# The first token group of a hybrid gMLP / latent-attention layer, reordered to follow its weights

**Profiler page.** One profiled execution on the slowest core, in us unless ns is written; L12 is line 12 of the kernel. 1 busy time (PEld: TensorE's weight loads), 2 busy tenths in 40 slices (PEclk: granted clock), 3 DMA queues, 4 the chain that ended last, 5 costly groups with the idle time before them and its releaser, 6 DMA issues.

```text
span 625.1 us, 9714 instructions; the slowest of 8 cores (617.8 to 625.1 us)
## 1 busy us (share of the span) xinstructions
PE 542.5 (87%) x2730; PEld 227.1 (36%) x2780; DVE 428.6 (69%) x584; ACT 379.8 (61%) x592; POOL 72.3 (12%) x71
## 2 busy tenths in 40 slices
PE   0138969989999999999799998989999999999995
PEld 0123434434544544444233322323333333333332
DVE  2332574295466475456677999998979789797876
ACT  3124785774584674563555767666776776777653
POOL 1335300440050140330000000000000000000000
PEclk9999978789999999999899999999999999999998
DMA  8999954051121100008970334020311111020243
GB/s 229 330 298 333 313 149 122 1 146 15 19 81 55 19 0 1 2 8 127 180 193 0 102 128 139 25 88 28 134 35 69 67 69 68 1 102 34 75 157 141
DMA packets 20050, 63.76 MB, mean 102 GB/s; under 512 B 4512, under 2 KB 5408, under 8 KB 17952
## 3 DMA queue, kind: packets, MB, share of 16 engines
q1 hardware_dynamic: 15264, 57.11, 27.3%
q0 software_dynamic: 4736, 6.03, 6.9%
HBM read 58.29 MB, written 10.88 MB: 111 GB/s over the span
## 4 chain that ended last, share of the span: by engine, by line
PE 64%; DVE 11%; issue 8%; ACT 6%; DMA 6%; POOL 2%; SPq 1%; DVEq 0%; ACTq 0%; POOLq 0%
PE p_A L433 10%; PE p_O L646 9%; PE p_A L622 8%; PE p_M L697 7%; PE p_A L626 6%; PE p_O L433 5%; DVE s_accD L1283 5%; PE p_A L442 4%; DMA s_sgb<-w_ada 4%; POOL s_sga L1405 2%; PE p_M L469 2%; PE p_O L442 2%; PE p_M L670 2%; ACT s_PT L929 1%; DVE s_xn L1011 1%
## 5 line engine op out<-in xcount | busy, mean ns | idle before, releaser
L929 ACT ACTIVATE s_PT<-p_A 128x1024 bf16<-128x1024 f32 x160 | 163.5, 1023 | 89.2 <-PE p_A L626 62.0
L1283 DVE TENSOR_TENSOR s_accD<-s_accD,s_PT 128x1024 f32<-128x1024 f32 x152 | 185.7, 1222 | 19.8 <-ACT s_PT L929 9.5
L646 PE MATMUL p_O<-s_PT,s_ckv_tok 128*128 128x512 bf16 x314 | 94.8, 382 | 8.7 <-ACT s_PT L929 6.1
L622 PE MATMUL p_A<-s_QpT,s_ckvT 128*128 128x512 bf16 x309 | 93.5, 381 | 2.5 <-DVE s_aout L1243 1.7
L626 PE MATMUL p_A<-s_QrR,s_KrT 64*128 64x512 bf16 x256 | 50.1, 388 | 0.0
L1085 DVE TENSOR_REDUCE s_ss<-s_sga 128x4 f32<-128x512 f32 x20 | 13.6, 684 | 52.8 <-POOL s_sga L1405 52.8
L622 PEld LDWEIGHTS p_A<-s_QpT,s_ckvT 128*128 128x128 bf16 x320 | 31.0, 98 | 40.9 <-issue 4.5
L646 PEld LDWEIGHTS p_O<-s_PT,s_ckv_tok 128*128 128x128 bf16 x320 | 24.9, 97 | 49.5 <-issue 33.4
L455 PE MATMUL p_A<-s_sc_b,s_hT 128*128 128x2 bf16 x128 | 4.5, 165 | 35.9 <-DVE s_hT L1021 20.2
L1405 POOL TENSOR_TENSOR s_sga<-s_vt 128x512 f32<-128x512 f32 x20 | 21.7, 1083 | 109.8 <-ACT s_vt L822 109.8
L626 PEld LDWEIGHTS p_A<-s_QrR,s_KrT 64*128 64x128 bf16 x256 | 12.3, 93 | 54.9 <-issue 54.9
(11 more groups left out here) (276 smaller groups left out, 856.0 us busy)
## 6 DMA issues: line engine op xcount, KB each, us to landing
s_xres<-xs SPq DMA_DIRECT2D x15, 512.0 KB, 4.0
ys<-s_yres SPq DMA_DIRECT2D x12, 512.0 KB, 2.9
s_xin<-xs SPq DMA_DIRECT2D x8, 512.0 KB, 6.0
s_wo_st<-w_o SPq DMA_DIRECT2D x8, 512.0 KB, 4.0
s_xin<-xp SPq DMA_DIRECT2D x4, 512.0 KB, 9.2
s_QpT<-w_ada SPq DMA_DIRECT2D x2, 1024.0 KB, 11.9
s_aout<-w_ada SPq DMA_DIRECT2D x2, 1024.0 KB, 16.2
s_sgb<-w_ada SPq DMA_DIRECT2D x2, 1024.0 KB, 20.9
```

Of the source, the lines that this page charges most:

```text
L622: pe.matmul(ps[:, hh * 512:(hh + 1) * 512], lhsT=ckvT[:, k0:k0 + 128], rhs=QpT[:, q0:q0 + 512], start=True, stop=False)
L646: ins = pe.matmul(psO[:, hh * 512:(hh + 1) * 512], lhsT=ckv_tok[:, c * 128:(c + 1) * 128], rhs=PT[U % 4][:, hh * 512:(hh + 1) * 512], star ...
L929: act.activation(out=PT[U % 4][:, :], in_=psA[U % 2][:, :], func=AF.Exp).then_inc(a_exp, 1)
L1283: dve.tensor_tensor(out=ad[:, :], in0=ad[:, :], in1=PT[U % 4][:, :], op=ALU.add).then_inc(v_acc, 1)
```

**Starting point.**

| what | us |
|---|---|
| median of three runs | 627.1 |
| the profiled execution, its own time | 626.67 |
| its span, slowest core (core 4) | 625.1 |
| spans of the eight cores | 617.8 to 625.1 |
| TensorE busy, core 4 | 542.5 (87%) |
| VectorE busy | 428.6 (69%) |
| ScalarE busy | 379.8 (61%) |
| GpSimd busy | 72.3 (12%) |

**Task.**

```python
h = _rmsnorm(x, norm_g) * (1 + scale) + shift            # adaLN; scale, shift, gate from silu(cond) @ w_ada
u, v, g_a, c_q, c_kv, k_rope, g_b = _split_in(h @ w_in)
u = gelu(u); v = _rmsnorm(gelu(v), g_v)                   # per head of 128
a_out = u * (einsum('hpq,bnqhd->bnphd', w_s, v) + b_s) * silu(g_a)
q = (_rmsnorm(c_q, q_norm_g) @ w_uq); ckv = _rmsnorm(c_kv, kv_norm_g)
# latent attention: scores q.k over 128 nope dims and 64 rope dims, softmax, values from ckv
y = concatenate([a_out, attn * silu(g_b)]) @ w_o
out = _rmsnorm(x + gate * y, final_g)
```

**Modification.** Group 0's list is written anew. The projections come in the order v, u, ck, ga; the gb projection goes to the end of the list, behind the transposes for group 1. `wprep` moves from behind `u` to behind `ga`; `vr` (the scaled v) from ahead of `ga` to behind `ctq`; `xrs`, which writes group 1's rows on VectorE, from ahead of the queries to behind `mix`; the eight `ps` steps move from group 1 into group 0, ahead of `trk`. For v, u and ck TensorE opens all four banks at once and does chunks 0 to 3 for all four, then chunks 4 to 7, waiting for one half of the weights at a time (`first_group`). Both halves of ga are cast by VectorE; gb's staging moves to the area of ck; its casts stand behind `mix` on VectorE and behind the last prompt exp on ScalarE. SyncE issues w_uqr, g_v, kv_norm_g, w_uqnT and w_ukT later, rows 6 and 7 of x before gb, and gb once both halves of ck are cast. GpSimd issues the rope tables once gb's first half has landed. A pair of `ps` steps now does four matmuls over 128 rows and then four over 64 rows, alternating between the two row halves and the two banks.

```diff
     if g == 0:
-        out = [("v", 0, t) for t in range(4)] + [("u", 0, h) for h in range(4)] + [("wprep",)]
-        out += [("ck", 0, t) for t in range(4)] + [("ckr", 0), ("vr", 0), ("xsq", 1, 0), ("xsq", 1, 1)]
...
+        out = [("v", 0, t) for t in range(4)] + [("u", 0, h) for h in range(4)] + [("ck", 0, t) for t in range(4)]
+        out += [("ckr", 0), ("ga", 0, 0), ("ga", 0, 1), ("ga", 0, 2), ("ga", 0, 3), ("wprep",), ("ctq", 0), ("vr", 0)]
...
+        out += [("trk", 1, q) for q in range(4)] + [("gb", 0, h) for h in range(4)]
         return out
     out = []
-    if g == 1:
-        out += [("ps", p, c, hh) for p in range(2) for c in range(2) for hh in range(2)]
...
+            def first_group(key, n):
+
+                bank = [open_f((key, 0, i)) for i in range(4)]
+                for half in range(2):
+                    pe.wait_ge(*cast_done(key, half))
+                    for i in range(4):
+                        for kc in range(4 * half, 4 * half + 4):
+                            w = w_in[key][:, kc * n:(kc + 1) * n]
+                            h = hT[0][:, kc * 512:(kc + 1) * 512]
+                            if key == "u":
+                                ins = pe.matmul(bank[i], lhsT=w[:, i * 128:(i + 1) * 128], rhs=h, start=(kc == 0),
+                                                stop=(kc == 7))
+                            else:
+                                ins = pe.matmul(bank[i][:, 0:n], lhsT=h[:, i * 128:(i + 1) * 128], rhs=w,
+                                                start=(kc == 0), stop=(kc == 7))
+                        if half == 1:
+                            ins.then_inc(F_full, 1)
...
+                    if g == 0 and h == 0:
+                        pe.wait_ge(*fdone(("wprep", 0)))
+                        pe.wait_ge(*fdone(("wprep", 1)))
...
+                    for hh in range(2):
+                        for s in range(2):
+                            k0, q0 = tok0(0, 2 * s + c), 3 * 2048 + (2 * p + hh) * 512 + s * 256
+                            pe.matmul(bank[hh][:, s * 256:(s + 1) * 256], lhsT=ckvT[:, k0:k0 + 128],
+                                      rhs=QpT[:, q0:q0 + 256], start=(s == 0), stop=False,
+                                      skip_group_check=True)
...
-                    if g == 0 and t == 3:
+                    if g == 0 and t == 2:
                         cast("u")
...
+                    if PS_N[step] == 7:
+                        cast("gb")
...
+                    if g == 0 and t == 0:
+                        cast("ck")
                     if g == 0 and t == 3:
-                        cast("ck")
+                        cast("ga")
+                        cast("ga", 1)
...
+                    if g == 0 and t == 3:
+                        cast("gb")
...
+            sp.wait_ge(*cast_done("ck", 0))
+            sp.wait_ge(*cast_done("ck", 1))
+            load_w("gb")
```

More of the change, by code:

```diff
@@ L26 @@
 W_ORDER = ("v", "u", "ck", "ga", "gb")
+CAST_V = (("v", 0), ("u", 0), ("ck", 0), ("ga", 0), ("ga", 1), ("gb", 0))
+CAST_A = (("v", 1), ("u", 1), ("ck", 1), ("gb", 1))
 def group_plan(g):
@@ L393, in blk, with cast_done @@
             return 3 if g == 0 else g - 1
+        def cast_done(key, half):
+            if (key, half) in CAST_V:
+                return v_cast, CAST_V.index((key, half)) + 1
+            return a_cast, CAST_A.index((key, half)) + 1
         RX_N = {s: n + 1 for n, s in enumerate([s for s in PLAN_A if s[0] in ("xst", "xrs")])}
@@ L423, in need_w @@
                 if g == 0:
-                    i = W_ORDER.index(key)
-                    pe.wait_ge(v_cast, i + 1)
-                    pe.wait_ge(a_cast, i + 1)
+                    pe.wait_ge(*cast_done(key, 0))
+                    pe.wait_ge(*cast_done(key, 1))
+            def first_group(key, n):
[14 more added lines that the diff above has]
+                            ins.then_inc(F_full, 1)
             def feature_major(step, key):
@@ L493, in tensor_program @@
                             pe.wait_ge(*tdone(("trk", g, q)))
-                    token_major(step, "v", 512)
+                    if g > 0:
+                        token_major(step, "v", 512)
+                    elif step[2] == 0:
+                        first_group("v", 512)
                 elif kind == "ck":
-                    token_major(step, "ck", 448)
+                    if step[1] > 0:
+                        token_major(step, "ck", 448)
+                    elif step[2] == 0:
+                        first_group("ck", 448)
+                elif kind == "u" and step[1] == 0:
+                    if step[2] == 0:
+                        first_group("u", 512)
                 elif kind in ("u", "ga", "gb"):
@@ L551, in tensor_program @@
                     ins.then_inc(F_full, 1)
-                elif kind == "ps":
-                    _, p, c, hh = step
-                    bank = open_f(step)
+                elif kind == "ps" and step[3] == 0:
+                    _, p, c, _ = step
+                    bank = [open_f(("ps", p, c, hh)) for hh in range(2)]
                     if PS_N[step] == 0:
@@ L560, in tensor_program @@
                         pe.wait_ge(*fdone(("qr", 0, 1)))
-                    h = 2 * p + hh
-                    for s in range(2):
-                        k0 = tok0(0, 2 * s + c)
-                        q0 = 3 * 2048 + h * 512 + s * 256
-                        r0 = 3 * 1024 + p * 512 + s * 256
-                        pe.matmul(bank[:, s * 256:(s + 1) * 256], lhsT=ckvT[:, k0:k0 + 128], rhs=QpT[:, q0:q0 + 256],
-                                  start=True, stop=False)
-                        ins = pe.matmul(bank[:, s * 256:(s + 1) * 256], lhsT=KrT[hh * 64:hh * 64 + 64, k0:k0 + 128],
-                                        rhs=QrU[hh * 64:hh * 64 + 64, r0:r0 + 256], start=False, stop=True)
-                    ins.then_inc(F_full, 1)
+                    for hh in range(2):
[4 more added lines that the diff above has]
+                                      skip_group_check=True)
+                    for s in range(2):
+                        k0, r0 = tok0(0, 2 * s + c), 3 * 1024 + p * 512 + s * 256
+                        for hh in range(2):
+                            ins = pe.matmul(bank[hh][:, s * 256:(s + 1) * 256],
+                                            lhsT=KrT[hh * 64:hh * 64 + 64, k0:k0 + 128],
+                                            rhs=QrU[hh * 64:hh * 64 + 64, r0:r0 + 256], start=False, stop=(s == 1),
+                                            skip_group_check=True)
+                            if s == 1:
+                                ins.then_inc(F_full, 1)
                 elif kind == "ppv":
@@ L836, in scalar_program @@
                     bank = fbank(step)
-                    if g == 0 and t == 2:
-                        cast("ga")
                     act.wait_ge(F_full, ffull(step))
@@ L860, in scalar_program @@
                     act.activation(out=sga[h % 2][:, :], in_=fbank(step), func=AF.Silu).then_inc(fdone(step)[0], 1)
-                    if g == 0 and h == 1:
-                        cast("gb")
                 elif kind == "gb":
@@ L990, in vector_program, with cast @@
             dve.tensor_copy(out=ident_b[:], in_=idf[:, :]).then_inc(v_const, 1)
-            def cast(key):
+            def cast(key, half=0):
                 n = W_COLS[key][1]
-                dve.wait_ge(d_win[key][0], 16)
-                dve.tensor_copy(out=w_in[key][:, 0:4 * n], in_=win_st[key][0][:, 0:4 * n]).then_inc(v_cast, 1)
+                dve.wait_ge(d_win[key][half], 16)
+                dve.tensor_copy(out=w_in[key][:, half * 4 * n:(half + 1) * 4 * n],
+                                in_=win_st[key][half][:, 0:4 * n]).then_inc(v_cast, 1)
             for step in PLAN_A:
@@ L1164, in vector_program @@
                                           op=ALU.mult).then_inc(v_vn, 1)
-                    if g == 0:
-                        cast("gb")
                 elif kind == "ctk":
```

54 lines of the change are left out of this document (24 added, 30 removed).

**Predicted.** Bound by full DMA until about 83 us, then TensorE, partly at half clock, with a fixed sequence behind 115 us. Group 1's first v bank at 109.8 + 510.6 + 1.6 = 622.0, less 0.5: 621.5 us; range 617 to 626.

**After the run.** Change in run time: -1.3%.

The changed kernel takes 619.28 us in the median (618.4 to 619.6 for the runs counted) where the kernel before takes 627.1 in the same comparison. The ratio is 0.9865, 95% interval 0.9843 to 0.9887. A second comparison on another chip gave 0.9871 (0.9851 to 0.9891). The profiled execution took 618.98 us, with a span of 617.4 on its slowest core, so again 1.6 us lie around the span. Executions in which a die ran slower at a lower clock are left out of every ratio here, and so are cores 6 and 7 in the table's row for gb's first cast on ScalarE, whose profile is of such an execution. The predicted time was 621.5: the direction holds, and the gain was 2.2 us larger than forecast.

The account below looks back on a forecast made before the run.

Parts of the forecast that it names:

- The 0.5 us that I gave for fewer slow matmuls in v: First v matmuls on core 4: starting earlier, they may lose less to the half clock, 0.5 us off the total.
- the chain: Predicted times on core 4, from v's start at 46.6 us to group 1's first full v bank at 109.8.
- The queries: Twelve query matmuls from 82.3 us, behind a 3.9 us wait for VectorE: half clock, 5.1 us, to 87.4.
- it lands as now or earlier: Weight DMA of u and ck: u's halves cast in time if landing so; 1.7 us less data time ahead.
- The pairs: Prompt scores, 128-row and 64-row matmuls regrouped: four pairs take 3.4 us instead of 6.8 at the full clock.
- gb's clock loss: gb's 32 matmuls, 6.9 us at full clock from 98.5: 2.7 us lost to half clock, bounds nothing to 5.1.
- the milestone: Group 1's first full v bank: predicted at 109.8 us instead of 115.4 on core 4, 5.6 us earlier.
- The tail: From group 1's first full v bank to the end: a fixed sequence, 510.6 us taken from core 3.
- A: Rival, small gain, 624.5 us: gb at half clock for 10 us, or its weights 3 us late; chance 0.20.
- B: Rival, large gain, 618 us: no clock fall in gb (2.7 less) and a faster start (0.9); chance 0.17.
- C: Rival, slower, 630 us: the clock stays at half from the wait at 78 us through gb; chance 0.05.
- D: Rival, nothing gained, 627 us: group 1 ends on something fixed in time; chance 0.06.

Follow-up runs that it names:

- the last experiment: The changed kernel with w_qr made early, behind the casts of ga, and gb's first cast on ScalarE; second comparison, ratio 0.9861 to the kernel before.
- the kernel with both moves: The changed kernel with w_qr made early and gb's first cast on ScalarE; ratio to the kernel before 0.9841, in its second comparison 0.9861.

**Where the prediction held and where not, step by step.**

**The rows up to the queries held within a microsecond.** On core 1: v from 47.20 (predicted 46.6), the norms of ck at 72.92 (72.1), the first query at 83.23 (82.3) behind a wait of 4.17 us (3.9) whose releaser is w_qp on VectorE. The delay of 0.6 to 0.9 us is there from the start. The 0.5 us that I gave for fewer slow matmuls in v did not come on this core: v took 9.9 us, 47.20 to 57.09, where the chain had 9.6. It came on core 4, with 8.8.

**The queries were mis-sized, and two misses cancelled.** I had all twelve query matmuls at the half clock, 5.1 us. On core 1 they took 4.3 (83.23 to 87.50), on core 4 3.6, because the clock came back before they ended. On core 1 this made up for the late start, and gb began at 98.70 where I had 98.5. That agreement is partly luck: I had ScalarE's s_hT as the last thing ahead of gb, and what ended last were the transposes, which waited for VectorE's s_hT at 96.98 and ran at half pace. On core 4, for which the chain was written, the misses add up: gb began at 97.46, and the first v bank was full at 106.62, 3.2 us ahead of the chain.

**One wait was missing, on some cores.** I had ga run behind ck with a short wait. Its second half lands about when ck ends: core 0 of the changed kernel waited 1.75 us, and core 1 of the last experiment 3.13; core 1 of the changed kernel, whose steps are read here, did not wait. By "it lands as now or earlier" I had settled u and ck and never asked it of ga, which now stands right behind them. gb's DMA cost nothing, as predicted: GpSimd, which waits for gb's first half, went on at 77.76 on core 1, 13 us ahead of its cast.

**The pairs held in work, and were more in clock.** 3.4 us were predicted for the four pairs; on core 1 they run from 89.59 to about 93.1. The prediction listed "up to 5.1" us for the half clock of the old scores as one item in a sum that it then cut to 6. On core 4 of the kernel with pairs alone it was 3.4 us. The experiments show that the pairs, with their matmuls and the clock, carry most of the change: alone they give 1.1%, and the full change without them 0.6%. The two don't add up to 1.35%, so the parts overlap.

**gb's clock loss was mis-sized.** I took 2.7 us, by analogy with the idle time ahead of the queries. gb's 32 matmuls ran from 98.70 to 106.49, 7.8 us for 6.9 of work: 0.9 lost. The fall began in the transposes, between which TensorE waits anyway (0.78 from 95.0 to 98.7), and only its end reached gb. On core 4 gb lost 0.2 us, and on core 0 nothing (99.54 to 106.44). Core 1's 0.9 is 1.8 us less than predicted; with gb's start 0.2 later and the v bank 0.3 longer, the milestone comes 1.3 us earlier, at 108.52 instead of 109.8.

**The tail was mis-sized too.** I added core 3's 510.6 us, the longest of before, to a milestone that all cores were to share. The changed kernel has 507.6 to 508.9. That everything behind the milestone is a fixed sequence was read from two cores, 3 and 4; over all eight cores of before the tail is 506.3 to 510.6. The falls of the clock behind the milestone make the difference: core 3 of before has one between 128 and 138 us and another between 285 and 310, core 1 of after has only the later one. First core 3 of before, then core 1 of after:

```profile
128.00:138.00 10.00, 7.65 (x25) 3.38 (x26) 10.00 (x33) 7.03 (x11) 1.49 (x2) 0.83 1.01 243
285.00:310.00 25.00, 21.53 (x100) 7.89 (x99) 14.55 (x19) 12.21 (x15) 1.48 (x2) 0.86 0.83 150
```

```profile
128.00:138.00 10.00, 10.00 (x60) 5.01 (x59) 6.29 (x17) 6.74 (x10) 0.00 (x0) 1.00 0.77 173
285.00:310.00 25.00, 21.08 (x98) 6.95 (x97) 17.73 (x20) 13.65 (x15) 1.48 (x2) 0.86 0.88 173
```

Cores with no fall behind the milestone have the shortest tails, whenever their milestone comes: 506.3 and 506.4 us on cores 0, 1 and 6 of before (first v bank at 111.4 to 114.6), and 506.4 to 506.5 on cores 1, 2 and 3 of the kernel with both moves in its second comparison (108.5 to 112.2). Every core of the changed kernel has one such fall. What decides whether a fall comes is open. The sum was 108.52 + 508.9 + 1.6 = 619.0 against 109.8 + 510.6 + 1.6 less the 0.5 that I gave for a faster start. The two misses have the same sign, 1.3 and 1.7 us, and the 0.5, which core 1 did not gain, happened to cover a part of them; against the median, which lies 0.3 above this execution, 2.2 us are left.

**The rivals.** A (a small gain by a long half clock in gb) did not come, but its mechanism is real: the kernel without pairs shows it on core 3, 0.50 from 95 to 105.4. B (a large gain, 618, by no fall of the clock in gb) was nearer in time than the forecast, 1.3 us off against 2.2, and two thirds of its mechanism came on core 1, where 0.9 us were lost in gb (I had taken 2.7 and B nothing); on core 0 it came whole. C fell: the clock came back within the queries, and the scores ran at 1.00 (89.5 to 93.1). D fell: the milestone moved and the end with it. Its argument that the tail is alike on all cores does not hold, as said above.

**What to carry to other kernels.**

Ask of a stretch at half clock not only which idle time stands ahead of it but which matmuls are in it: with matmuls alternating between 128 and 64 rows TensorE was busy throughout and still fell to the lower level on most cores, and putting the halves side by side saved more time than the matmuls' own part of it. Before a piece of work is moved to an idle engine, read that engine's own list, and who waits for what stands behind. Before a step is moved ahead, ask on every core when its data lands. And when several falls of the clock follow each other, an earlier start can be partly taken back: judge an edit by the end of the slowest core, not by the wait that it shortens.
